# Sample attention of a sparse-attention step: three sequences in flight, value steps behind key banks, new values loaded

**Profile.** One profiled execution on the slowest core, in us unless ns is written; L12 is line 12 of the kernel. 1 busy time (PEld: TensorE's weight loads), 2 busy tenths in 40 slices (PEclk: granted clock), 3 DMA queues, 4 the chain that ended last, 5 costly groups with the idle time before them and its releaser, 6 DMA issues.

```text
span 3216.9 us, 59558 instructions
## 1 busy us (share of the span) xinstructions
PE 3084.0 (96%) x22622; PEld 2843.8 (88%) x22622; DVE 1528.2 (48%) x2587; ACT 1184.5 (37%) x1768; POOL 431.7 (13%) x568
## 2 busy tenths in 40 slices
PE   7999999999999999999997888899799999999998
PEld 6888888899999999999995555799799999999998
DVE  5333335455453333333764555555544444444455
ACT  5333334232322333333773333333343333333443
POOL 5444442001010110001001223000000000000000
PEclk9999999999999999999998999899899999999999
DMA  8766665668787876654325889554344444544543
GB/s 260 258 188 212 191 213 175 219 211 272 249 288 241 287 250 201 207 177 143 119 68 170 293 303 343 192 187 153 95 148 157 145 146 152 154 146 143 157 140 103
DMA packets 429382, 623.88 MB, mean 194 GB/s; under 512 B 14359, under 2 KB 358360, under 8 KB 428016
## 3 DMA queue, kind: packets, MB, share of 16 engines
q1 hardware_dynamic: 372690, 411.16, 40.1%
q0 software_dynamic: 55696, 210.54, 19.7%
q10 hardware_dynamic: 864, 0.34, 0.0%
HBM read 603.26 MB, written 35.25 MB: 198 GB/s over the span
## 4 chain that ended last, share of the span: by engine, by line
PE 92%; DVE 3%; DMA 2%; issue 1%; ACT 1%; SPq 1%; POOLq 0%; POOL 0%; DVEq 0%; ACTq 0%
PE bank L1425 22%; PE bank L1427 21%; PE bank L1426 21%; PE bank L1352 4%; PE bank L1350 4%; PE bank L1351 4%; PE bank L1293 3%; PE bank L1381 2%; PE bank L1613 2%; PE bank L1661 1%; PE bank L1621 1%; PE bank L1314 1%; PE bank L1652 1%; PE bank L1570 1%; DMA sb_raw<-in_w_in 1%
## 5 line engine op out<-in xcount | busy, mean ns | idle before, releaser
L1956 DVE TENSOR_TENSOR sb_w_lo<-sb_raw,sb_w_hi 128x1024 fp32r<-128x1024 f32 x592 | 724.2, 1224 | 682.3 <-ACT sb_w_hi L956 654.9
L1425 PE MATMUL bank<-sb_act_hi,sb_w_hi 128*128 128x320 f32 x3200 | 1002.2, 313 | 23.7 <-DVE sb_act_lo L1983 14.0
L1427 PE MATMUL bank<-sb_act_lo,sb_w_hi 128*128 128x320 f32 x3200 | 992.2, 310 | 0.0
L1426 PE MATMUL bank<-sb_act_hi,sb_w_lo 128*128 128x320 f32 x3200 | 992.2, 310 | 0.0
L956 ACT ACTIVATE sb_w_hi<-sb_raw 128x1024 fp32r<-128x1024 f32 x592 | 624.1, 1056 | 854.8 <-PE bank L1427 834.3
L1425 PEld LDWEIGHTS bank<-sb_act_hi,sb_w_hi 128*128 128x128 f32 x3200 | 604.3, 189 | 36.4 <-issue 25.6
L1426 PEld LDWEIGHTS bank<-sb_act_hi,sb_w_lo 128*128 128x128 f32 x3200 | 604.3, 189 | 0.0
L1427 PEld LDWEIGHTS bank<-sb_act_lo,sb_w_hi 128*128 128x128 f32 x3200 | 603.7, 189 | 0.0
L1903 DVE TENSOR_TENSOR sb_keyT_lo<-bank,sb_keyT_hi 128x512 fp32r<-128x512 f32 x256 | 176.6, 691 | 304.6 <-ACT sb_keyT_hi L893 304.4
L1425 PE MATMUL bank<-sb_hid_hi,sb_w_hi 128*128 128x320 f32 x1024 | 317.5, 310 | 0.0
L1427 PE MATMUL bank<-sb_hid_lo,sb_w_hi 128*128 128x320 f32 x1024 | 316.4, 309 | 0.0
(11 more groups left out here) (381 smaller groups left out, 3351.6 us busy)
## 6 DMA issues: line engine op xcount, KB each, us to landing
sb_raw<-in_w_mlp SPq DMA_DIRECT2D x64, 2048.0 KB, 9.0
sb_raw<-in_w_in SPq DMA_DIRECT2D x60, 2048.0 KB, 8.3
sb_ada_half<-in_w_ada POOLq DMA_DIRECT2D x64, 1024.0 KB, 7.9
sb_ada_raw<-in_w_ada SPq DMA_DIRECT2D x16, 2048.0 KB, 12.3
sb_krow<-in_cache_nsa_kv SPq DMA_DIRECT2D x128, 256.0 KB, 4.6
sb_vrow<-in_cache_nsa_kv POOLq DMA_DIRECT2D x128, 256.0 KB, 5.7
sb_raw<-in_w_conv_proj SPq DMA_DIRECT2D x8, 2048.0 KB, 8.3
sb_raw<-in_w_attn_proj SPq DMA_DIRECT2D x8, 2048.0 KB, 8.3
```

What stands on the lines that cost most here:

```text
L1425: mm(out, w_hi[:, buf, k, :], x_hi[:, kk, :], start=(kk == 0), stop=False)
L1426: mm(out, w_lo[:, buf, k, :], x_hi[:, kk, :], start=False, stop=False)
L1427: last = mm(out, w_hi[:, buf, k, :], x_lo[:, kk, :], start=False, stop=(kk == KT - 1))
L1956: V.tensor_tensor(w_lo[:, buf], raw[:, (t // 2) % 2, CH * ch:CH * ch + CH, P * (t % 2):P * (t % 2) + P], w_hi[:, buf].bitcast(F32), ALU.su ...
```

**Old kernel.**

| | before |
|---|---|
| time, median of 3 runs | 3213.75 us |
| profiled execution, its own time | 3218.59 us |
| its span | 3216.9 us |
| TensorE busy over the span | 96% |
| VectorE, ScalarE, GpSimd busy | 48%, 37%, 13% |
| HBM traffic over the span | 198 GB/s |
| sample keys from the cache | 128 loads of 256 KB |
| sample values from the cache | 128 loads of 256 KB |
| window keys, window values | 8 loads of 1024 KB each |
| compressed keys, compressed values | 8 loads of 254 KB each |

**Task.**

```python
def nsa_sample(q, kv, cw, cache, page_table, win):
    k_cmp, v_cmp, k_slc, v_slc, k_win, v_win = kv
...
    past = cache[page_table].reshape(DB, past_len, N_KV_KINDS, N_KV_HEADS, HEAD_DIM)
    full = jnp.concatenate([past, kv_rows.astype(past.dtype)], axis=1)
    q_pos = past_len + jnp.arange(DS)
    o_cmp, o_slc = nsa_global(q, full[:, :, 0], full[:, :, 1], full[:, :, 2], full[:, :, 3], q_pos, cw, False)
...
    wk = jnp.concatenate([win, jnp.stack([k_win, v_win], axis=2).astype(win.dtype)], axis=1)
...
    o_win = local_attend(q, wk[:, :, 0], wk[:, :, 1], (diff >= 0) & (diff < WINDOW))
...
    o_attn = (g[:, :, 0] * o_cmp + g[:, :, 1] * o_slc + g[:, :, 2] * o_win).reshape(B, S, N_HEADS * HEAD_DIM)
```

**Modification.** The sample pipeline holds three sequences: step (a, b, n) turns and scores the keys of n, turns the probabilities of b and weighs three of its value chunks, and weighs the fourth value chunk and the window of a. Each key bank of four turns is followed by one value step of four products, or one of five for the rest. The maximum of the selected branch is taken in four parts as its scores come, and its exponential in four parts, each of which releases its own turns. The past keys have four places and the window keys two. New values are no longer turned but loaded from the outputs in DRAM, where the kernel has stored them. The first key chunk, the compressed keys of sequence 0 and its new rows are fetched or copied before the prompt's units end; compressed keys and values have semaphores of their own. `sample_steps` now runs ten steps instead of nine.

```diff
-        krow = at("krow", [P, 3, 4, KVW], A_S)
+        krow = [at(f"krow{i}", [P, 4, KVW], o) for i, o in enumerate((A_KV, A_S, A_X, A_X + 8192, A_KV + 18432, A_X + 28672))]
         kT = at("kT", [P, 2, NKV, 512], A_S + 24576)
 
-        vrow = [at(f"vrow{i}", [P, 4, KVW], o) for i, o in enumerate((A_RING, A_RING + 8192, A_KV, A_KV + 8192, A_KV + 16384))]
-        k_new_all = at("k_new_all", [P, 16, NSM], A_RING + 16384)
+        vrow = [at(f"vrow{i}", [P, 4, KVW], o) for i, o in enumerate((A_RING, A_RING + 8192, A_S + 8192, A_S + 16384, A_KV + 10240))]
+        k_new_all = at("k_new_all", [P, 16, NSM], A_X + 24576)
...
-        kc_s = at("kc_s", [P, 2, NKV, NC_S], A_RING + 47168)
+        PTcs = [at("PTcs0", [NC_S, P], A_RING + 46656), at("PTcs1", [NC_S, P], A_KV + 26624)]
+        kc_s = [at("kc_s0", [P, NKV, NC_S], A_KV + 8192), at("kc_s1", [P, NKV, NC_S], A_RING + 47168)]
         vc_s = at("vc_s", [NC_S, 2, NKV, P], A_RING + 51232)
...
-            step(None, 0, 0, True)
-            with eng.Fori(0, NB // 2 - 1) as i:
-                step(i * 2, i * 2 + 1, 1, True)
-                step(i * 2 + 1, i * 2 + 2, 0, True)
-            step(NB - 2, NB - 1, 1, False)
-            step(NB - 1, None, 0, False)
+            step(None, None, 0, 0, True)
+            step(None, 0, 1, 1, True)
+            with eng.Fori(0, NB // 2 - 2) as i:
+                step(i * 2, i * 2 + 1, i * 2 + 2, 0, True)
+                step(i * 2 + 1, i * 2 + 2, i * 2 + 3, 1, True)
+            step(NB - 4, NB - 3, NB - 2, 0, True)
+            step(NB - 3, NB - 2, NB - 1, 1, False)
+            step(NB - 2, NB - 1, None, 0, False)
+            step(NB - 1, None, None, 1, False)
...
 
                 for pg in range(4):
                     page = sp.value_load(page_ids[0:1, ds(b * NPAGE + 4 * c + pg, 1)], min_val=0, max_val=A["cache_nsa_kv"].shape[1] - 1)
-                    if pg == 0:
-
-                        sp.wait_ge(s_ktr, b * 20 + (-8, -4, 4, 8)[c] + 2 * CREDIT)
-                    sp.dma_start(krow[:, c % 2, pg, :],
-                                 cache[ds(page, 1), :, 2, :].rearrange("a p n -> p (a n)")).then_inc(s_kd[c % 2], 16)
-
+                    if pg == 0 and (not isinstance(b, int) or b > 0):
+                        sp.wait_ge(s_ktr, b * 20 + 4 * c - 16 + 2 * CREDIT)
+                    sp.dma_start(krow[c][:, pg, :],
+                                 cache[ds(page, 1), :, 2, :].rearrange("a p n -> p (a n)")).then_inc(s_kd[c], 16)
+
+            def window_load(b, par):
+                sp.dma_start(krow[4 + par][:, :, :], win[ds(b, 1), :, :, 0, :].rearrange("a p c n -> p (a c) n")).then_inc(s_kd[4 + par], 16)
+
+            sp.wait_ge(s_w1pd, 4)
+            sp.wait_ge(s_rev, 8)
+            keys_load(0, 0)
             sp.wait_ge(s_chunk, 2 * T_WA + CREDIT)
-            keys_load(0, 0)
             keys_load(0, 1)
+            sp.wait_ge(s_oev, NU)
+            keys_load(0, 2)
+            keys_load(0, 3)
+            window_load(0, 0)
             sp.wait_ge(s_sel, 1)
 
-            def window_and_keys(b, more):
-                sp.wait_ge(s_ktr, b * 20 + 2 * CREDIT)
-                sp.dma_start(krow[:, 2, :, :], win[ds(b, 1), :, :, 0, :].rearrange("a p c n -> p (a c) n")).then_inc(s_kd[2], 16)
-                keys_load(b, 2)
-                keys_load(b, 3)
-                if more:
-                    keys_load(b + 1, 0)
-                    keys_load(b + 1, 1)
-
-            with sp.Fori(0, NB - 1) as b:
-                window_and_keys(b, True)
-            window_and_keys(NB - 1, False)
-
+            def keys_and_window(b, par, first=False):
+                for c in range(4):
+                    keys_load(b, c)
+                if not first:
+                    sp.wait_ge(s_ktr, b * 20 - 20 + 2 * CREDIT)
+                window_load(b, par)
+
+            keys_and_window(1, 1, True)
+            with sp.Fori(1, NB // 2) as i:
+                for par in range(2):
+                    keys_and_window(i * 2 + par, par)
+
+            sp.wait_ge(s_ktr, 20 * NB + 2 * CREDIT)
             for done in s_gast:
                 sp.wait_ge(done, 64)
             sp.wait_ge(s_oev, NU)
...
+            compressed_keys(0, 0)
             for t in range(16):
                 gate_store(t)
 
...
+                pool.dma_start(vnew[par][:, 0, :], A["out_kv_sample"][0, ds(b, 1), :, 3].rearrange("a s h d -> (a s) (h d)")).then_inc(s_vn[par], 16)
+                pool.dma_start(vnew[par][:, 1, :], A["out_win_sample"][0, ds(b, 1), WIN - NSTEP:WIN, 1].rearrange("a s h d -> (a s) (h d)")).then_inc(s_vn[par], 16)
                 pool.dma_start(vrow[4][:, :, :], win[ds(b, 1), :, :, 1, :].rearrange("a p c n -> p (a c) n")).then_inc(s_vd[4], 16)
 
-            compressed(0, 0)
+            compressed_values(0, 0)
+            pool.wait_ge(s_rowdma[2], 16 * (3 + 2 + NB))
             values(0, 0, True, chunks=(2, 3))
...
+            def sample_act(a, b, n, par, more):
+                bst, nst = st2[1 - par], st2[par]
+
+                def keys_copy(pc, hd):
+                    act.wait_ge(s_ktr, n * 20 + 4 * pc + hd + 1 + 2 * CREDIT)
+                    act.wait_ge(s_ssc, n * 6 + (pc if pc >= 2 else 0) + CREDIT)
+                    act.activation(kT[:, pc % 2, hd, :], bank[0][:, :], ACT.Copy).then_inc(s_ktev[0], 1)
+
+                def exps(f):
+
+                    act.wait_ge(s_sm, b * 2 + (1 if f < 4 else 2))
+                    w = S_s[:, 512 * f:512 * f + 512 + (NSTEP if f == 3 else 0)] if f < 4 else W_s[:, :]
+                    total = bst[:, 16 + f:17 + f] if f < 4 else bst[:, 8:9]
+                    act.activation(w, w, ACT.Exp, scale=SCALE, bias=bst[:, 4 + f // 4:5 + f // 4], accum_out=total).then_inc(s_sexp, 1)
+
...
+            def sample_pe(a, b, n, par, more):
+
+                def keys_turn(pc, h):
+
+                    slot = pc if pc < 4 else 4 + par
+                    if h == 0:
+                        pe.wait_ge(s_kd[slot], n * 64 + 64 if pc < 4 else n * 8 + (16, 8)[par])
+                    pe.wait_ge(s_ktev[h % 2], banks_before(n, pc) + h // 2 + CREDIT)
+                    for k in range(4):
+                        last = tr(bank[h % 2][:, P * k:P * k + P], krow[slot][:, k, P * h:P * h + P], ident[:, :])
+                    last.then_inc(s_ktr, 1)
...
-                    pe.wait_ge(s_so, n - 1 + CREDIT)
-                    for br in range(2):
-                        for h in range(NKV):
-                            last = tr(bank[6 + br][0:NSTEP, P * h:P * h + P], knew[par][:, 8 * br + 4 + h, :], ident[:, :])
-                    last.then_inc(s_vnt, 1)
...
+                def weigh_chunk(q, c, k, drained):
+
+                    if k == 0:
+                        pe.wait_ge(s_ktev[c % 2], prob_banks_before(q, c, drained) + 1 + CREDIT)
+                        pe.wait_ge(s_vd[c], q * 64 + 64)
+                    last = weigh(1, PTs[:, 4 * c + k, :], vrow[c][:, k, :], c == 0 and k == 0, False)
+                    if k == 3:
+                        last.then_inc(s_spv, 1)
+
+                def weigh_rest(q, k, drained):
+
+                    if k == 0:
+                        for f in (4, 5):
+                            pe.wait_ge(s_ktev[f % 2], prob_banks_before(q, f, drained) + 1 + CREDIT)
+                        pe.wait_ge(s_vn[par], q * 16 + (32, 16)[par])
+                        pe.sem_inc(s_pass[1], 1)
+                        weigh(1, PTn[:, 0, :], vnew[par][:, 0, :], False, True)
+                        pe.wait_ge(s_vd[4], q * 16 + 16)
+                    weigh(2, PTs[:, 16 + k, :], vrow[4][:, k, :], k == 0, False)
+                    if k == 3:
+                        weigh(2, PTn[:, 1, :], vnew[par][:, 1, :], False, True).then_inc(s_spv, 1)
+
...
+                for k in range(4):
+                    if n is not None:
+                        keys_turn(0, k)
+                    if a is not None:
+                        weigh_chunk(a, 3, k, b is None)
+                for k in range(4):
+                    if n is not None:
+                        keys_turn(1, k)
+                    if a is not None:
+                        weigh_rest(a, k, b is None)
+                if n is not None:
+                    pe.wait_ge(s_cexp, n * 2 + 1)
+                    tr(bank[7][0:NC_S, 0:P], C_s[:, 0:NC_S], ident[:, :]).then_inc(s_selp, 1)
+                    scores(0)
+                    pe.wait_ge(s_cexp, n * 2 + 2)
+                    mm(bank[7][:, P:P + NSB], PTcs[par][:, :], selw[0:NC_S, :], start=True, stop=True).then_inc(s_selp, 1)
                 if b is not None:
                     probs_turn(0)
                     probs_turn(1)
+                if a is not None:
+                    pe.wait_ge(s_os, a * 3 + 3)
+                    pe.wait_ge(s_so, a + CREDIT)
+                    tr(bank[6][:, 0:P], os_row[:, :], ident[:, :]).then_inc(s_sot, 1)
                 if n is not None:
                     pe.wait_ge(s_sel, n * 12 + 5)
```

(122 more changed lines are left out.)

213 lines of the change are left out of this document (73 added, 140 removed).

**After the run.** The changed kernel takes 3179.54 us, the median of 4 runs (3178.37 to 3180.38), beside 3215.28 us for the kernel before over 4 runs.

What follows compares the result with a forecast made beforehand. The sample stage was taken as bound by TensorE with its waits, then by transfers after the change. Sequences -17, start -12 and drain +4 sum to -25 us, giving 3189 us, between 3172 and 3206.

Steps and rivals of the forecast that it cites:

- Two waits of TensorE go, over 4 us of each 35: Sample attention: waits for copies of new values and turned keys vanish, over 4 us of each 35 us sequence.
- Transfers then set the pace, floor 31.5 us, I take 32.5: Steady sample sequences: loading 11.0 MB at 349 GB/s takes at least 31.5 us; 32.5 us taken, saving 17 us.
- The start saves 12 us: Start of sample attention: earlier compressed keys, new keys and first key chunk save 12 of 21 us.
- The drain costs 4 us: End of sample attention: pipeline drains one step longer, with last value chunk and window left, plus 4 us.
- The way to the other side: Sample attention: later-freed value places, shorter copy cover; 35.5 us a sequence, drain 6, no start gain, 3224 us; slower 0.07.

**Why the prediction was right, and by how much it was too small.**

The prediction said faster by about 25 us, 3189 us, from 3172 to 3206. The kernel gained 35.7 us and took 3179.54 us, ratio 0.9882 (0.987 to 0.9894). That this lies in the range is in part luck: with the sequences at their measured gain and the rest of the sum as forecast it would have been 3214 - 39 - 12 + 4, about 3166 us, below the range; a drain 6 us longer than forecast and a start gain 2 us smaller brought it back, and the traces' parts add up to 3.5 us more than the medians differ.

**The main cause.** A sequence of the sample attention fell from 34.96 to 29.34 us, seven times -5.6 = -39.3 us in the traces; the earlier start gave 9.7 us more and a longer drain took 10.2 back. The 35 us were held by two limits of nearly the same size, one above the other, and most of the gain came only because the change lowered both:

- TensorE's own chain. With four key places, their loads and the early fetches put into the kernel before, and nothing else, a sequence still took 34.7 us and the kernel 3214.2 us, ratio 0.9993 (0.9983 to 1.0003). TensorE waited 12.3 us for the copies of new values and 21.1 us for those of key banks over six sequences.
- The key loads. With all of the change but the key and window loads released at their old times, for two places, a sequence took 33.0 us, TensorE waited 17.3 us for keys, and the kernel took 3207.26 us, ratio 0.9961 (0.9947 to 0.9976).

Going up from the kernel before in steps: new loads alone 0.9993; with new values loaded 0.994 (0.9923 to 0.9956); with three sequences in flight as well, but banks in blocks and the maximum whole, 0.9902 (0.9884 to 0.992); all of it 0.9882. New values loaded without new places gave 0.9959 (0.9942 to 0.9976). The load side is worth 0.07% ahead of the rest, its early start included, and the release times of the four places 0.79% behind it, so no list of gains by part can be added up.

**"Two waits of TensorE go, over 4 us of each 35."** Right in size. TensorE was idle for 6.1 us of a 35.00 us sequence and is for 1.2 us of a 29.84 us one. Wrong in what the removed wait for key banks is worth: it was put down to the value step behind each bank. With the banks of a chunk turned in one go and the value steps behind them the kernel took 3175.86 us, ratio 0.9864 (0.9842 to 0.9885), no slower than the change. TensorE then waits again for key copies, but a sequence of the same work is busy for 26.2 us instead of 28.6: a chunk of four banks and its value steps took 3.63 us in blocks, with a wait of 0.33 us in it, and 3.65 us mixed, with none, so 3.30 us of work against 3.65.

What did pay beside the loads and the new values, two comparisons show:

- The maximum in parts. With banks in blocks, the whole maximum brought back a wait of 1.82 us for VectorE in each step, and a sequence took 30.5 us instead of 28.8 (ratio 0.9902, 0.9884 to 0.992, against 0.9864). With banks mixed it took 30.1 instead of 29.34 us, and the ratios overlap (0.9899, 0.9883 to 0.9916, against 0.9882). From 1770 to 1960 us TensorE waited 10.7 us for VectorE's key copies with neither, 5.9 with the mixing alone and 1.9 with the parts alone. So both hide the same wait in part, and the maximum in parts does it without the mixing's cost.
- The third sequence in flight, with what came with it. It brings eight value steps to the head of the step, where the kernel before turned two chunks of keys with nothing between. With banks in blocks and the maximum whole a sequence needs 30.5 us, against 32.6 with nine steps, the new loads and the loaded new values. Between those two traces TensorE's idle time fell from 5.0 to 4.0 us of a sequence and its busy time from 27.5 to 26.7, the clock's part. That the moved value work does this is argued from where it stands; the order on VectorE and ScalarE changed as well.

What VectorE does while TensorE waits at the head of a step stands in its own timeline of the kernel before, a reduction of 2.29 us and then the first key copy:

```profile
1877.30 2.29 DVE L2271 TENSOR_REDUCE sb_st<-sb_S_s 128x1 f32<-128x2056 f32 x1
1879.63 0.15 DVE L2272 TENSOR_SCALAR sb_st<-sb_st 128x1 f32<-128x1 f32 x1
1879.83 0.69 DVE L2255 COPY sb_kT<-bank 128x512 f32<-128x512 f32 x1
```

Holding the turns until the whole exponential is done changed nothing (0.9887, 0.987 to 0.9903).

**"Transfers then set the pace, floor 31.5 us, I take 32.5."** This is the step that failed, and it mis-sized the largest term: 7 x 2.5 = 17 us forecast, 39.3 measured. The floor was scaled from a stretch with 325 GB/s at a share of 0.93, as if 1.00 were full. In the changed kernel three sequences run at 365, 369 and 372 GB/s with shares of 1.03 and 1.04, and with the banks in blocks at 374 to 375 GB/s; 11.0 MB at 375 GB/s are 29.3 us. And in the changed kernel even this is not what binds: with 0.79 MB less for each sequence it stayed at 29.36 us and the kernel at 3181.01 us, ratio 0.9883 (0.986 to 0.9906). TensorE, busy 28.6 of 29.8 us, is the limit, with the transfers close beneath it: in blocks, TensorE needed 28.9 us for each of four sequences and waited 3.0 us for keys in the next. The Trainium skill, "DMA: Bandwidth & Descriptors", section "Specifications", puts the HBM limit of a core at about 358 GB/s; the trace of one core alone passes it by 2 to 4% over whole sequences. The same page's measured table (section "Measured (HBM→SBUF, 128 partitions, SWDGE, issued from GpSimd)"), which is for one core with its neighbour idle, has 341 GB/s for 1 MB and 425 for 16 MB, and this trace lies between them.

**A term the sum had not: the clock.** In the kernel before the granted clock was 0.93 from 1800 to 1960 us, after it 1.00. It falls behind the head of a step, where TensorE only turns banks and waits: after the 2.06 us wait for the new values, eight score products took 1.94 us, and 1.06 us elsewhere in the step, that is, the lower level of 1.2 GHz instead of 2.4. In three of five sequences it was so from the score products on; in the other two they still took 1.07 us, and the eight turns behind them 1.93 and 1.95. Here is the timeline of the kernel before at that place:

```profile
1886.61 0.55 PE L1643 MATMUL bank<-sb_ident,sb_C_s 128*127 128x128 f32 x1 [2.06 <-DVE sb_vnew L2289]
1887.09 1.94 PE L1621 MATMUL bank<-sb_kT,sb_q_s 128*32 128x512 f32 x8
...
1889.41 1.95 PE L1652 MATMUL bank<-sb_ident,sb_S_s 128*128 128x128 f32 x8
```

In the kernel after, the same two groups take 1.07 us each at the same place, so that these two alone gave back 0.87 + 0.88 = 1.75 us of a sequence in which both had run at the lower level. No run separates the waits from the eight banks of turns with nothing between. One wait alone did not always do it: with banks in blocks and the maximum whole, a wait of 1.82 us in each step, the clock was 1.00 in three of five sequences and 0.95 in two. The Trainium skill, "TensorE: Matmul & The Clock Gate", section "HAM oscillation — how this bites in real kernels", describes a kernel whose waits for loads between bursts of products put the clock back each time. This trace agrees in kind: the lower level comes back in every one of the five sequences. The waits here are for VectorE's copies, and shorter than those of the page's example.

**"The start saves 12 us."** Measured 9.7 in the traces of the pair, and 12.1 with the load side alone. Those marks move with what the prompt's attention took; counted from its last turn of outputs to the first window scores (43.7 us before) they are 9.1 and 10.6. About right, a little too much.

**"The drain costs 4 us."** It cost 10.2. Only after all keys of the last sequence are turned does SyncE now load the attention gate and the convolution branch, 2560 KB each, since key places lie in that memory. The queue's timeline shows them at 1962.21 us in the kernel after, 3.5 us before the last window scores are copied, and 10.8 and 18.7 us pass until they land, so that they share the engines with the last value chunks, which TensorE waits 8.92 us for:

```profile
1962.21 0.33 SPq L609 DMA_DIRECT2D sb_ga<-scratch_attn_gate  x1
1962.66 0.83 SPq L613 DMA_DIRECT2D sb_mx<-scratch_conv_branch  x1
```

Before, they were issued at 1994.60 us, 20 us ahead of that mark. The two causes can be told apart by the other runs. With nine steps and the new key places the drain was 31.8 us, and 32.8 with new values loaded too, against 25.8 and 25.2 without the new places: 6 to 8 us come with the load side, which the sum had at nothing. The tenth step adds the rest, 3 to 4 us up to the 36.0 of the changed kernel (33.2 to 36.6 in the seven kernels with ten steps), near the 4 us forecast. That it is these two loads within the load side is read from the traces; no run moved them.

**The way to the other side,** 3224 us by value places that are freed a step later, did not come: apart from the drain TensorE waited for no cached values in the steady part.

What stays open: how much of the 0.4% between nine steps and three sequences in flight is the moved value work, and how much the changed order on VectorE and ScalarE, which came with it and was not run by itself.

**What to carry to other kernels.**

Where an engine's waits and a load schedule give nearly the same period, a part tried alone can measure as nothing (0.9993 here) and be worth some 25 us once the other limit is gone; try it both alone and as the last part missing. Count a wait of TensorE twice: the idle time, and, where the clock falls behind it, the slower products that follow. Mixing two kinds of small products to hide a wait can cost as much busy time as it hides (28.6 against 26.2 us a sequence here); shortening what the other engine does first, the maximum in parts, had no such cost. The kernel with value work put at the head of the step, where there was none, was the faster one; mixing it bank by bank did not pay. And when new buffers take memory that the next stage loads into, ask what those loads will collide with in the drain.

**What the runs showed of the hardware.**

A DMA share of 1.00 is no ceiling in this view: stretches of 30 us with shares of 1.03 and 1.04 moved 365 to 372 GB/s by mixed page loads of 256 KB and window loads of 1024 KB from two queues, and 375 GB/s with the banks in blocks. The time from issue to landing was longer, for loads that are also issued earlier: a 256 KB key load took 7.5 us in the median after, 4.6 before.

Groups of four turns and eight value products in alternation kept TensorE busy for longer than the same products in groups of sixteen and thirty-two: 28.6 against 26.2 us a sequence, both at a granted clock of 1.00.
